# One layer of a sparse-attention decoder on eight cores: the first compression and the scores ahead of V, the transposes among V's products

## The chip, the cores and the metric

The kernel runs on one Trainium2 chip, on all 8 of its cores (two dies of four). Every core computes 64 of the 512 tokens and needs nothing from another core. The metric is the device time of the slowest core in microseconds, and the median over several runs.

## What is computed

One layer of native sparse attention with a gated MLP behind it, for 512 tokens of 1024 channels, 16 heads of 64 in 4 groups (cut to what matters):

```python
h = rmsnorm(x, attn_norm)
q, kc, vc, ks, vs, kw, vw, gate_logit = jnp.split(h @ w_in, splits, axis=-1)
gates = jax.nn.sigmoid(gate_logit).reshape(B, T, G, R, 3)
def compress(a, pos, w1, w2):          # windows of 32 tokens, stride 16
    blk = a[:, cmp_idx] + pos[None, None, :, None, :]
    return jax.nn.gelu(blk.reshape(B, n_cmp, G, CMP_BLOCK * Dh) @ w1) @ w2
k_cmp, v_cmp = compress(kc, ...), compress(vc, ...)
# three softmaxes with ALiBi: over compressed keys, selected blocks, window
o = g[..., 0:1] * o_cmp + g[..., 1:2] * o_sel + g[..., 2:3] * o_win
x = x + o @ w_out
x = x + conv_glu_mlp(rmsnorm(x, mlp_norm))
return rmsnorm(x, final_norm)
```

With 512 tokens the 16 selected blocks are all 8 blocks, so the selected branch is causal attention over everything, and so is the window of 512.

## The kernel before, in words

Every core gets its own window of 512 tokens that ends with its 64 own ones; the two tokens ahead of them are the halo of the convolution. Each engine runs one program in a fixed order by hand, with semaphores between them, so that an instruction that waits holds back all that stands behind it on its engine.

All weights come as 102 tiles of 512 KB (128 rows of 4 KB) in one list on SyncE's queue: 0 to 3 KC/VC, 4 to 11 Q, 12 to 15 the keys KS and KW, then V (`N_V`), the first layer of the compression (`N_W1`, 8 tiles, four for the keys and four for the values), the output projection (28 to 35), the MLP up (36 to 79) and down (80 to 101). A ring of 10 slots holds them: tile n goes where tile n - 10 lay, and its DMA is issued when that one is used up (`wait_used`), or, if it is one of the `SPLIT` tiles, when VectorE has made its low part (`wait_low`). The memory of the split weights and of the normed input is free once the V projection is over; from tile `first_late` on, 14 more slots (`LATE`) lie there, and SyncE waits for the last V tile before it issues the first of them. SyncE takes the list in order.

The projections of K and V run in float32r with a high and a low part. ScalarE makes the high part of a tile (`high(i)`, line 515), VectorE the low one (`lows(i)`, line 666), in a ring of three; TensorE makes three products for each block of channels.

The order of TensorE's work: KC/VC (4 tiles), Q for own and halo tokens (lines 915, 922), the gates (lines 954, 955), the keys (lines 905 to 907), V (line 1061, 96 products), then 32 steps of the compression's first layer (line 1088, 4 records to a step, 16 steps for keys and 16 for values). Within these steps stand, by `with_w1`, eight pairs of score products (`scores`, line 990, after every third step), the compressed keys (line 1028, second layer) and the halo's scores (line 998). A pair of scores fills two banks, and the next pair waits until VectorE has added the bias and taken the minimum (`masks`, line 738; `pe.wait_ge(masked, 2 * i)`). Then come the compressed scores (lines 1046, 1048), 20 units of transposes (lines 1015, 1019, 1021; four transposes to a unit, each unit then copied out by ScalarE or VectorE in turn), with the compressed values (line 1035) after the eighth, then the products of probabilities and V (line 1107), the output projection and the MLP (lines 1162, 1177 up, 1187 down).

On VectorE the order around V is `keys(1, 0)`, the low part of the second V tile, `keys(1, 1)`, the low part of the third, that of the fourth, then `masks(0, 10)`. On ScalarE it is the same V tiles' high parts, then the four copies of V out of its banks (line 600), then the exponentials.

Of the kernel before, what the change touches and what calls it, by code (L numbers as in the profile page):

```python
# [20 lines left out]
F32 = mybir.dt.float32  # L21
F32R = mybir.dt.float32r
ALU = mybir.AluOpType
# [46 lines left out]
N_V = N_KW + PAIRS  # L70
N_W1 = N_V + 4
N_OUT = N_W1 + 2 * CJ // 4
# [3 lines left out]
SPLIT = [n for n in range(N_W1) if not N_Q <= n < N_KS]  # L76
# [15 lines left out]
WARM = 24  # L92

# [71 lines left out]
def build(nc):  # L165
    x_d = nc.dram_tensor("xT", [P, KT, T], F32, kind="ExternalInput").ap()
# [11 lines left out]
    with ExitStack() as ctx:  # L178
# [26 lines left out]
        hq = sb("hq", [P, KT, Q])  # L205
        to_rows, to_halo = sb("to_rows", [Q, 2, OWN]), sb("to_halo", [Q, BRANCHES * HEADS, HALO])
# [8 lines left out]
        gate_tok, gates, gates_h = sb("gate_tok", [OWN + HTOK, GATES]), sb("gates", [P, UNITS, 3]), sb("gates_h", [BROWS, HEADS, 3])  # L215
# [153 lines left out]
        @block.sync  # L369
        def _(sp):  # L370
            def x_part(i):
                sp.dma_start(xT[:, 2 * i:2 * i + 2, :], x_d[:, 2 * i:2 * i + 2, :]).then_inc(x_in[i], 16)  # L372

            for n in range(N_END):
                s, before = slot_of(n)
                if n == 1:

                    for i in range(4):
                        x_part(i)
                elif n in (2, 3, 4):  # L380

                    sp.wait_ge(x_in[n - 1], 16)
                if before in SPLIT:

                    wait_low(sp, split_index(before))
                elif before is not None:
                    wait_used(sp, before)
                elif s == RING:

                    wait_used(sp, N_V + 3)  # L390
                sp.dma_start(slots[s][:, :], w_d[n]).then_inc(slot_in[s], 16)
                if n == N_V:
                    sp.dma_start(x1[:, :], xq_d).then_inc(own_in, 16)
                    sp.dma_start(x1h[:, :], xh_d).then_inc(own_in, 16)
                if n == N_DOWN:

                    sp.wait_ge(o_ready, PAIRS)
                    sp.dma_start(fgain[:, :], fg_d).then_inc(fgain_in, 16)
            sp.wait_ge(out_done, 1)
            sp.dma_start(out_d, result[:, :]).then_inc(stored, 16)  # L400
            sp.wait_ge(stored, 16)

        @block.gpsimd
        def _(pool):
# [17 lines left out]
            for e in range(2):  # L422
                g_.tensor_copy(to_rows[:, e, :], ident[0:Q, 0:OWN]).then_inc(const_ready, 1)
            g_.tensor_copy(to_halo[:, :, :], ident[0:Q, OWN:Q].unsqueeze(1).broadcast_to([Q, BRANCHES * HEADS, HALO])).then_inc(const_ready, 1)
# [54 lines left out]
            g_.tensor_tensor(hq[:, :, :], xT[:, :, Q0:T], vec[:, V_AGAIN:V_AGAIN + KT].unsqueeze(2).broadcast_to([P, KT, Q]), ALU.mult).then_inc(hq_done, 1)  # L479
# [22 lines left out]
        def _(act):  # L502
# [59 lines left out]
            for r, c in ((slice(0, OWN), TB), (slice(OWN, OWN + HTOK), TB + 1)):  # L562
                a.activation(gate_tok[r, :], sc[1][r, 0:GATES], ACT.Identity, scale=rstd_tok[r, c:c + 1]).then_inc(gate_copied, 1)
# [28 lines left out]
            high(i_v + 3)  # L592

# [8 lines left out]
            for t in range(TB):  # L602
                v_tokens(t)
# [52 lines left out]
        def _(dve):  # L656
# [120 lines left out]
            lows(i_v + 3)  # L777
            masks(0, 10)
            gelu_begin(0)
            factors(0)  # L780
            gelu_end(0)
            masks(10, 16)
            dve.wait_ge(cmp_ready, 1)
            for e in range(2):
                v_.tensor_copy(kc_g[half(e), :, :], bank[1][half(e), 0:P].rearrange("p (h e n) -> p h e n", e=2, n=NC)[:, :, e, :]).then_inc(cmp_done, 1)
            masks(16, PROBS)
            factors(1)
# [19 lines left out]
            gelu_begin(1)  # L807
            pt_unit(dve, v_.tensor_copy, 1, pt_dve)
            dve.wait_ge(c_exp, 1)
            v_.tensor_reduce(sums_c[:, :], pc[:, :, :], AX, ALU.add).then_inc(c_step, 1)  # L810
            gelu_end(1)
# [7 lines left out]
            for n in range(5, PROBS + 3, 2):  # L819
                pt_unit(dve, v_.tensor_copy, n, pt_dve)  # L820
                if n == 9:
                    dve.wait_ge(cmp_ready, 2)
                    v_.tensor_copy(vc[:, :], bank[0][0:NC, 0:KV]).then_inc(cmp_done, 1)
# [64 lines left out]
        def _(pe):  # L888
# [58 lines left out]
            for k in range(KT):  # L947
                own_tokens(N_Q + k, tr[0], hq[:, k, :], k == 0, k == KT - 1)
            for k in range(KT):
                halo_tokens(N_Q + k, tr[1], hq[:, k, :], k == 0, k == KT - 1)  # L950
# [16 lines left out]
            pe.wait_ge(gate_copied, 2)  # L967
            t_.matmul(sc[1][:, 64:64 + GATES], to_rows[:, :, :].rearrange("p e t -> p (e t)"), gate_tok[0:Q, :], start=True, stop=True).then_inc(gates_ready, 1)
            t_.matmul(sc[1][0:BROWS, P:P + GATES], to_halo[:, :, :].rearrange("p h t -> p (h t)"), gate_tok[0:Q, :], start=True, stop=True)\
# [31 lines left out]
            def transposes(n):  # L1001

                dst = bank_t(n)
                if n >= 4:
                    pe.wait_ge(pt_dve if n % 2 else pt_act, n // 2 - 1 + (n % 2 == 0 and n - 4 >= PROBS - 1))
                elif n == 0:
                    pe.wait_ge(masked, PROBS)
                elif n == 2:
                    pe.wait_ge(c_step, 3)
                if n < PROBS:  # L1010
# [13 lines left out]
            def compressed_keys():  # L1024
                pe.wait_ge(w2_in, 32)
                pe.wait_ge(gel_done, 2)
                for h in range(HH):
                    m = t_.matmul(bank[1][:, 0:P], w2k[:, h, :], gel[:, 0, h, :], start=(h == 0), stop=(h == HH - 1))
                m.then_inc(cmp_ready, 1)

            def compressed_values():
                pe.wait_ge(gel_done, 4)
                for g in range(GROUPS):
                    for h in range(HH):
                        m = t_.matmul(bank[0][0:NC, g * HD:(g + 1) * HD], gel[:, 1, h, g * NC:(g + 1) * NC], w2v[:, h, :], start=(h == 0), stop=(h == HH - 1))
                m.then_inc(cmp_ready, 1)
# [14 lines left out]
            pe.wait_ge(k_done, 2)  # L1051
            for i in range(4):
                s = parts(N_V + i)
                for t in range(TB):
                    if i == 0 and t == 2:
                        pe.wait_ge(k_done, 4)
                    ts = slice(t * P, (t + 1) * P)
                    for kk in range(2):
                        k = 2 * i + kk
                        for h_, w_ in ((hT_h, wh), (hT_l, wh), (hT_h, wl)):  # L1060
                            m = t_.matmul(bank[t][:, :], h_[:, k, ts], w_[:, s, 512 * kk:512 * kk + 512],  # L1061
                                          start=(k == 0 and h_ is hT_h and w_ is wh), stop=(k == KT - 1 and w_ is wl))
                    if i == 3 and t < TB - 1:
                        m.then_inc(v_ready, 1)
                    elif t == TB - 1:
                        m.then_inc(split_used, 1)

            def with_w1(step):
# [4 lines left out]
                elif step == 24:  # L1073
                    compressed_keys()
                elif step == 27:
                    halo_scores()

            for c in range(2):
                pe.wait_ge(blk_done, 2 * GROUPS * (c + 1))

                pe.wait_ge(v_done, 2 * (c + 1))
# [148 lines left out]
def weight_tiles(w_in, cmp_w1, w_out, w_up, w_down):  # L1230
# [13 lines left out]
    w_v = np.concatenate([w_in[:, :, COL_VS:COL_VS + KV], w_in[:, :, COL_VW:COL_VW + KV]], axis=2)  # L1244
    tiles += [w_v[2 * i:2 * i + 2].transpose(1, 0, 2) for i in range(4)]
    for c in range(2):
        w1 = cmp_w1[c].reshape(CJ, P, HID)
        tiles += [w1[4 * i:4 * i + 4].transpose(1, 0, 2) for i in range(CJ // 4)]
    tiles += list(w_out.reshape(HEADS, HD, D)[heads].reshape(KT, P, D))
# [42 lines left out]
```

## Time and profile before

| | |
|---|---|
| median of 3 runs | 256.92 us (255.82 to 257.19) |
| the profiled execution | 256.68 us |
| its span, slowest core | 254.8 us (cores 251.0 to 254.8) |
| TensorE busy | 239.4 us (94%) |
| VectorE, ScalarE, GpSimd busy | 98.4, 68.6, 57.0 us |
| DMA | 57.93 MB, mean 227 GB/s |

The span is the time from the first to the last instruction of the slowest core; the time of the run has 1.9 us more. A share of 94% on TensorE says that the program is mostly its sequence of products; what the other engines and the DMAs cost shows only as gaps in that sequence, as products that take longer, or as a granted clock below 1.00.

### The profile page before, as it was taken

The page shows a single profiled execution, that of the slowest core. Times are in us where ns is not written, and L with a number is a line of the kernel's source. Part 1 is how long each engine was busy: PE and PEld are TensorE (multiplying, and loading weights), DVE is VectorE, ACT ScalarE, POOL GpSimd, SP SyncE. Part 2 cuts the span into 40 slices and gives each one's busy share as a digit, 9 for nine tenths or more (in the row PEclk, how much of TensorE's full clock was granted, in tenths as well). Part 3 has the DMA queues.
Part 4 walks back from the last instruction along what each step waited for, and adds up shares of the span by engine and source line. Part 5 has one row for each costly group of instructions (what it writes and reads, how often), then busy time and mean ns, then how long its engine had stood idle before and what let it go on. Part 6 is the DMA issues. An engine that isn't in the chain of part 4 may idle for free.

```text
span 254.8 us, 3714 instructions; the slowest of 8 cores (251.0 to 254.8 us)
## 1 busy us (share of the span) xinstructions
PE 239.4 (94%) x1477; PEld 141.5 (56%) x1477; DVE 98.4 (39%) x248; ACT 68.6 (27%) x131; POOL 57.0 (22%) x111
## 2 busy tenths in 40 slices
PE   8679999999999999997959999999999999999991
PEld 8458873678888887664749643432333323253330
DVE  3463619313543101465486310200436262558002
ACT  3459012183212113655323310101020303032001
POOL 3001060005950000226580000010505051452000
PEclk9889999979999999999997999999999999999998
DMA  7999970699834202999995000699999999999921
GB/s 172 269 306 316 319 290 3 148 303 319 285 97 149 87 0 74 259 313 325 331 330 185 0 3 0 177 272 349 314 313 366 321 334 334 305 310 329 347 101 41
DMA packets 16577, 57.93 MB, mean 227 GB/s; under 512 B 1840, under 2 KB 2480, under 8 KB 16560
## 3 DMA queue, kind: packets, MB, share of 16 engines
q1 hardware_dynamic: 15840, 56.50, 69.6%
q10 hardware_dynamic: 720, 1.20, 1.6%
q8 instruction: 12, 0.20, 0.3%
q14 instruction: 5, 0.04, 0.0%
HBM read 57.43 MB, written 0.26 MB: 226 GB/s over the span
## 4 chain that ended last, share of the span: by engine, by line
PE 59%; issue 20%; POOL 7%; DMA 5%; DVE 4%; ACT 2%; SPq 1%; POOLq 0%; DVEq 0%
PE bank L1061 9%; POOL conv L473 7%; PE bank L905 6%; PE bank L915 6%; PE bank L907 5%; PE bank L906 5%; DMA slot<-weights 5%; PE bank L1088 5%; PE bank L1162 4%; PE bank L990 3%; PE bank L1107 3%; PE bank L1015 3%; PE bank L922 3%; PE bank L1177 1%; SPq L372 1%
## 5 line engine op out<-in xcount | busy, mean ns | idle before, releaser
L1162 PE MATMUL bank<-slot,hT 128*64 128x512 f32 (+1 forms) x192 | 40.7, 563 | 0.0
L905 PE MATMUL bank<-hT_h,wh 128*128 128x512 f32 x64 | 26.8, 419 | 3.7 <-DVE hT_l L679 2.3
L473 POOL TENSOR_SCALAR conv<-uT,vec 128x64 f32<-128x64 f32 x44 | 18.6, 441 | 44.0 <-ACT uT L522 44.0
L907 PE MATMUL bank<-hT_l,wh 128*128 128x512 f32 x64 | 25.9, 405 | 0.0
L906 PE MATMUL bank<-hT_h,wl 128*128 128x512 f32 x64 | 25.9, 405 | 0.0
L1162 PEld LDWEIGHTS bank<-slot,hT 128*64 128x64 f32 x192 | 12.6, 136 | 23.1 <-issue 22.2
L515 ACT ACTIVATE wh<-slot 128x1024 fp32r<-128x1024 f32 x12 | 12.7, 1056 | 45.0 <-DMA slot<-weights 25.3
L862 DVE SCALAR_TENSOR_TENSOR conv<-uT,vec,conv 128x64 f32<-128x64 f32 x88 | 21.1, 282 | 8.8 <-POOL conv L473 3.7
L666 DVE TENSOR_TENSOR wl<-slot,wh 128x1024 fp32r<-128x1024 f32 x12 | 15.6, 1303 | 21.7 <-ACT wh L515 21.7
L738 DVE CUSTOM_DVE_ANT_0 prob<-bank,bias 128x512 f32<-128x512 f32 (+1 forms) x17 | 11.1, 688 | 26.6 <-PE bank L990 24.0
L1177 PE MATMUL bank<-slot,hT2h 128*32 128x512 f32 (+1 forms) x192 | 20.1, 560 | 0.0
L1187 PE MATMUL bank<-slot,aT 128*64 128x512 f32 x88 | 19.3, 594 | 0.0
L1088 PEld LDWEIGHTS bank<-blk,slot 128*128 128x128 f32 x128 | 15.2, 191 | 7.0 <-issue 6.9
L456 POOL TENSOR_TENSOR blk<-c,vec 128x256 f32<-128x256 f32 x16 | 13.4, 880 | 24.0 <-PE bank L964 24.0
L429 POOL TENSOR_TENSOR rstd_tok<-meansq,half_pow 128x6 f32<-128x6 f32 (+2 forms) x3 | 2.6, 873 | 65.9 <-DVE meansq L840 37.4
L1088 PE MATMUL bank<-blk,slot 128*128 128x128 f32 x128 | 17.0, 282 | 0.0
L905 PEld LDWEIGHTS bank<-hT_h,wh 128*128 128x128 f32 x64 | 12.6, 198 | 7.7 <-issue 2.1
L440 POOL TENSOR_SCALAR bias<-tab 128x512 f32<-128x512 f32 (+1 forms) x9 | 6.6, 740 | 40.7 <-DVE mn L738 40.7
L527 ACT ACTIVATE prob<-prob,mn 128x512 f32<-128x512 f32 (+1 forms) x17 | 12.1, 715 | 13.0 <-DVE mn L738 13.0
L628 ACT ACTIVATE u_tok<-bank,u_factor 128x512 f32<-128x512 f32 (+1 forms) x6 | 3.9, 652 | 40.5 <-PE bank L1177 40.5
L906 PEld LDWEIGHTS bank<-hT_h,wl 128*128 128x128 f32 x64 | 12.8, 200 | 2.5
L907 PEld LDWEIGHTS bank<-hT_l,wh 128*128 128x128 f32 x64 | 12.6, 197 | 2.8
(173 smaller groups left out, 314.5 us busy)
## 6 DMA issues: line engine op xcount, KB each, us to landing
slot<-weights SPq DMA_DIRECT2D x102, 512.0 KB, 12.6
xT_s<-xT SPq DMA_DIRECT2D x4, 512.0 KB, 9.7
tab<-positions ACTq DMA_DIRECT2D x1, 673.5 KB, 11.3
x<-x_own SPq DMA_DIRECT2D x1, 256.0 KB, 7.9
fgain<-final_gain SPq DMA_DIRECT2D x1, 256.0 KB, 13.2
out<-result SPq DMA_DIRECT2D x1, 256.0 KB, 2.0
wg<-w_gate ACTq DMA_DIRECT2D x1, 192.0 KB, 8.3
w2k<-w_k ACTq DMA_DIRECT2D x1, 128.0 KB, 12.8
```

What stands on the lines that cost most here:

```text
L473: g_.tensor_scalar(conv[:, c % 2, side, b, :], uT[:, c % 2, side, b, HALO:Q], vec[:, V_TAP + 2 * 2 * FT + m:V_TAP + 2 * 2 * FT + m + 1], v ...
L666: v_.tensor_tensor(wl[:, r, :], slots[slot_of(SPLIT[i])[0]][:, :], wh[:, r, :].bitcast(F32), ALU.subtract).then_inc(dve_low, 1)
L862: v_.scalar_tensor_tensor(conv[:, c % 2, side, b, :], uT[:, c % 2, side, b, tap:tap + OWN], gain(V_TAP + tap * 2 * FT + m), conv[:, c % 2, ...
L905: t_.matmul(dst[:, :], wh[:, s, c], hT_h[:, k, :], start=(k == 0), stop=False)
L906: t_.matmul(dst[:, :], wl[:, s, c], hT_h[:, k, :], start=False, stop=False)
L907: m = t_.matmul(dst[:, :], wh[:, s, c], hT_l[:, k, :], start=False, stop=(k == KT - 1))
L915: m = t_.matmul(dst[OWN * z:OWN * z + OWN, :], h[:, HALO:Q], slots[slot_of(n)[0]][:, DH * z:DH * z + DH], start=first, stop=last)
L1061: m = t_.matmul(bank[t][:, :], h_[:, k, ts], w_[:, s, 512 * kk:512 * kk + 512], start=(k == 0 and h_ is hT_h and w_ is wh), stop=(k == KT ...
L1088: m = t_.matmul(bank[2 * c + h][:, 0:P], w, blk[:, c, m_, :, :].rearrange("p g n -> p (g n)"), start=(m_ == 0), stop=(m_ == CJ - 1))
L1162: t_.matmul(bank[c % 2][OWN * z:OWN * z + OWN, 0:w], hT2[:, k, :], side(k, z), start=(k == 0), stop=(k == KT - 1))
L1177: m = t_.matmul(bank[2 + c % 2][r:r + HTOK, 0:w], hT2h[:, k, :], side(k, z), start=(k < 2), stop=(k >= KT - 2))
L1187: m = t_.matmul(sc[0][OWN * h:OWN * h + OWN, :], aT[:, f, :], slots[slot_of(N_DOWN + f)[0]][:, 512 * h:512 * h + 512], start=(f == 0), sto ...
```

## The change

1. W1, the first layer of the compression, moves ahead of V in the list of weights and on TensorE, with the score products that stand in its steps. W1 becomes tiles 16 to 23 and V tiles 24 to 27, and `first_late` goes from 30 to 38. So V's third tile now goes into the slot of W1's first.
2. The transposes go between V's products: after each of the 16 groups of six products as many units as `V_PLACES` says (18 of 20), the last two behind V. The compressed values stand after the third group.
3. The compressed keys and values go to bank `sc[1]`, the keys one step later. On VectorE two masks move ahead of `gelu_end(0)`, `gelu_begin(1)` moves ahead of `factors(1)`, the fourth V tile's low part goes behind the compressed values' copy, that of the third stays ahead of `masks(0, 10)`. On ScalarE the fourth high part and the copies of V go among the copies of the transposes.
4. The gates are made for 128 tokens in one product for each block of channels in place of one for 64 own tokens and one for 32 of the halo; `hq` holds 128 tokens, and one instruction on ScalarE scales them.
5. The input lies in memory as four quarters of 512 KB, each in one piece; before, a quarter was 128 pieces of 4 KB that begin every 16 KB.
6. The loads of the residual rows (`x_own`, `x_halo`), which follow the first V tile in SyncE's list, come later with it.

```diff
-N_V = N_KW + PAIRS
-N_W1 = N_V + 4
-N_OUT = N_W1 + 2 * CJ // 4
+N_W1 = N_KW + PAIRS
+N_V = N_W1 + 2 * CJ // 4
+N_OUT = N_V + 4
...
+V_PLACES = [0, 1, 0, 1, 1, 1, 2, 2, 2, 2, 2, 2, 1, 1, 0, 0]
...
-    first_late = N_W1 + RING
+    first_late = N_OUT + RING
...
-    x_d = nc.dram_tensor("xT", [P, KT, T], F32, kind="ExternalInput").ap()
+    x_d = nc.dram_tensor("xT", [KT // 2, P, 2, T], F32, kind="ExternalInput").ap()
...
-                sp.dma_start(xT[:, 2 * i:2 * i + 2, :], x_d[:, 2 * i:2 * i + 2, :]).then_inc(x_in[i], 16)
+                sp.dma_start(xT[:, 2 * i:2 * i + 2, :], x_d[i]).then_inc(x_in[i], 16)
...
-            for t in range(TB):
-                v_tokens(t)
             exps(0, 10)
             gelu_tanh(0)
             exps(10, PROBS)
             act.wait_ge(c_shifted, 1)
             a.activation(pc[:, :, :], pc[:, :, :], ACT.Exp, scale=-1.0).then_inc(c_exp, 1)
             gelu_tanh(1)
-            for n in range(0, PROBS + 3, 2):
+            pt_unit(act, copy, 0, pt_act)
+            high(i_v + 3)
+            for n in range(2, PROBS, 2):
                 pt_unit(act, copy, n, pt_act)
+            for t in range(TB - 1):
+                v_tokens(t)
+            v_tokens(TB - 1)
+            pt_unit(act, copy, PROBS + 1, pt_act)
...
-            lows(i_v + 3)
             masks(0, 10)
             gelu_begin(0)
+            masks(10, 12)
+            gelu_end(0)
             factors(0)
-            gelu_end(0)
-            masks(10, 16)
+            masks(12, 16)
...
             for k in range(KT):
-                t_.matmul(sc[1][0:OWN, 0:GATES], hq[:, k, HALO:Q], wg[:, k, :], start=(k == 0), stop=(k == KT - 1))
-                m = t_.matmul(sc[1][OWN:OWN + HTOK, 0:GATES], hq[:, k, 0:HTOK], wg[:, k, :], start=(k == 0), stop=(k == KT - 1))
+                m = t_.matmul(sc[1][:, 0:GATES], hq[:, k, :], wg[:, k, :], start=(k == 0), stop=(k == KT - 1))
...
             compressed_scores()
-            for n in range(PROBS + 3):
-                if n == 8:
-                    compressed_values()
+            n_t = 0
+            for i in range(4):
+                s = parts(N_V + i)
+                for t in range(TB):
+                    if i == 0 and t == HH:
+                        pe.wait_ge(gel_copied, 2 * HH)
...
+                    if i == 0 and t == 2:
+                        compressed_values()
+                    for _ in range(V_PLACES[TB * i + t]):
+                        transposes(n_t)
+                        n_t += 1
+            for n in range(n_t, PROBS + 3):
                 transposes(n)
```

## Rows read from the trace of the kernel before

**Rows 1.** The page's first line.

```profile
span 254.8 us, 3714 instructions; the slowest of 8 cores (251.0 to 254.8 us)
```

**Rows 2.** Timeline, TensorE: start, duration, instruction, [idle before]; V to the probabilities' products.

```profile
76.69 0.39 PE L1061 MATMUL bank<-wh,hT_h 128*128 128x512 f32 x1
...
98.46 1.50 PE L1088 MATMUL bank<-blk,slot 128*128 128x128 f32 x12
...
116.94 1.13 PE L990 MATMUL bank<-kT,qT 64*128 64x512 f32 x4 [1.38 <-DVE mn L738]
...
126.84 1.10 PE L1046 MATMUL bank<-kc_g,qT 64*128 64x32 f32 x16
...
128.12 1.97 PE L1015 MATMUL bank<-ident,prob 128*128 128x128 f32 x16
133.16 3.30 PE L1015 MATMUL bank<-ident,prob 128*128 128x128 f32 x16 [3.07 <-ACT pt L522]
...
137.68 4.10 PE L1015 MATMUL bank<-ident,prob 128*128 128x128 f32 x36
...
143.43 3.78 PE L1107 MATMUL bank<-pt,v 128*64 128x264 f32 x32 [0.55 <-ACT pc_T L522]
```

**Rows 3.** Busy time by stretch: PEclk is the granted clock.

```profile
52.00:54.00 2.00, 2.00 (x7) 1.52 (x6) 0.28 (x1) 1.74 (x3) 0.00 (x0) 0.50 0.94 298
...
134.00:136.00 2.00, 2.00 (x11) 2.00 (x10) 1.74 (x5) 0.89 (x2) 0.00 (x0) 0.50 0.97 320
...
138.00:140.00 2.00, 2.00 (x21) 2.00 (x19) 1.19 (x3) 1.20 (x2) 0.00 (x0) 1.00 0.00 0
```

**Rows 4.** DMA landings of weight tiles issued from 74 to 85 us.

```profile
L391 SPq DMA_DIRECT2D slot<-weights x3: 328/328/328, 74.6 to 84.7; - x3
...
DMA to landing us min/median/max: 3.8/4.0/4.0
```

**Rows 5.** Timeline, ScalarE: tiles 0 and 1, the last V tile, a copy of V.

```profile
4.65 1.06 ACT L515 ACTIVATE wh<-slot 128x1024 fp32r<-128x1024 f32 x1 [2.00 <-DMA slot<-weights]
...
16.61 1.06 ACT L515 ACTIVATE wh<-slot 128x1024 fp32r<-128x1024 f32 x1 [0.97 <-DMA slot<-weights]
...
82.39 1.06 ACT L515 ACTIVATE wh<-slot 128x1024 fp32r<-128x1024 f32 x1 [4.38 <-PE bank L1061]
...
98.66 0.69 ACT L600 ACTIVATE v<-bank,rstd_tok 128x512 f32<-128x512 f32 x1 [0.67 <-PE bank L1061]
```

**Rows 6.** Timeline, VectorE: the last V tile's low part, the first mask.

```profile
83.49 1.23 DVE L666 TENSOR_TENSOR wl<-slot,wh 128x1024 fp32r<-128x1024 f32 x1 [4.21 <-ACT wh L515]
101.06 0.69 DVE L738 CUSTOM_DVE_ANT_0 prob<-bank,bias 128x512 f32<-128x512 f32 x1 [16.35 <-PE bank L990]
```

**Rows 7.** Timeline, TensorE: the gates, the first key product, and the mean squares.

```profile
30.00 0.95 PE L936 MATMUL bank<-ones,sq 128*128 128x1 f32 x8
...
48.39 0.32 PE L954 MATMUL bank<-wg,hq 128*64 128x48 f32 x2
...
52.11 0.80 PE L905 MATMUL bank<-hT_h,wh 128*128 128x512 f32 x1
```

**Rows 8.** DMA landings of the five weight tiles issued from 159 us.

```profile
L391 SPq DMA_DIRECT2D slot<-weights x5: 328/371/669, 159.8 to 162.2; - x5
...
DMA to landing us min/median/max: 4.5/9.3/10.8
```

**Rows 9.** Busy time by stretch: the last two columns are the DMAs' share and GB/s.

```profile
165.00:185.00 20.00, 20.00 (x120) 6.59 (x120) 3.95 (x17) 1.87 (x3) 4.40 (x11) 1.00 1.00 311
185.00:205.00 20.00, 20.00 (x124) 6.84 (x118) 7.41 (x31) 4.34 (x8) 4.26 (x11) 1.00 0.99 333
```

**Rows 10.** DMA landing of the last weight tile.

```profile
L391 SPq DMA_DIRECT2D slot<-weights x1: 418/418/418, 228.1 to 228.1; - x1
...
DMA to landing us min/median/max: 17.5/17.5/17.5
```

**Rows 11.** Timeline, TensorE: the MLP's down projection, 20 of 22 tiles.

```profile
231.31 17.39 PE L1187 MATMUL bank<-slot,aT 128*64 128x512 f32 x80
```

More of the change, by code:

```diff
@@ L75 @@
 N_END = N_DOWN + FT
-SPLIT = [n for n in range(N_W1) if not N_Q <= n < N_KS]
+SPLIT = [n for n in range(N_OUT) if not N_Q <= n < N_KS and not N_W1 <= n < N_V]
 WHOLE = [n for n in range(N_END) if n not in SPLIT]
@@ L204, in build @@
         halves, quarters = sb("halves", [P, P]), sb("quarters", [P, P])
-        hq = sb("hq", [P, KT, Q])
-        to_rows, to_halo = sb("to_rows", [Q, 2, OWN]), sb("to_halo", [Q, BRANCHES * HEADS, HALO])
+        hq = sb("hq", [P, KT, P])
+        to_rows, to_halo = sb("to_rows", [P, 2, OWN]), sb("to_halo", [P, BRANCHES * HEADS, HALO])
         rstd = sb("rstd", [P, T])
@@ L214, in build @@
         kc_g, vc = sb("kc_g", [P, PAIRS, NC]), sb("vc", [NC, KV])
-        gate_tok, gates, gates_h = sb("gate_tok", [OWN + HTOK, GATES]), sb("gates", [P, UNITS, 3]), sb("gates_h", [BROWS, HEADS, 3])
+        gate_tok, gates, gates_h = sb("gate_tok", [P, GATES]), sb("gates", [P, UNITS, 3]), sb("gates_h", [BROWS, HEADS, 3])
         gel, gel2 = sb("gel", [P, 2, HH, P]), sb("gel2", [P, 2, HH, P])
@@ L561, in _ @@
             act.wait_ge(gate_ready, 1)
-            for r, c in ((slice(0, OWN), TB), (slice(OWN, OWN + HTOK), TB + 1)):
-                a.activation(gate_tok[r, :], sc[1][r, 0:GATES], ACT.Identity, scale=rstd_tok[r, c:c + 1]).then_inc(gate_copied, 1)
+            a.activation(gate_tok[:, :], sc[1][:, 0:GATES], ACT.Identity, scale=rstd_tok[:, TB - 1:TB]).then_inc(gate_copied, 1)
             act.wait_ge(c2_done, 2 * GROUPS)
@@ L590, in gelu_tanh @@
                 a.activation(gel2[:, c, :, :], gel2[:, c, :, :], ACT.Tanh, scale=GELU_C).then_inc(gel_tanh, 1)
-            high(i_v + 3)
             def v_tokens(t):
@@ L806, in _ @@
             v_.tensor_tensor(pc[:, :, :], pc[:, :, :], mn_c[:, :].unsqueeze(2).broadcast_to([P, UNITS, NC]), ALU.subtract).then_inc(c_shifted, 1)
-            gelu_begin(1)
+            gelu_end(1)
             pt_unit(dve, v_.tensor_copy, 1, pt_dve)
+            dve.wait_ge(cmp_ready, 2)
+            v_.tensor_copy(vc[:, :], sc[1][0:NC, KV:2 * KV]).then_inc(cmp_done, 1)
+            lows(i_v + 3)
             dve.wait_ge(c_exp, 1)
             v_.tensor_reduce(sums_c[:, :], pc[:, :, :], AX, ALU.add).then_inc(c_step, 1)
-            gelu_end(1)
             pt_unit(dve, v_.tensor_copy, 3, pt_dve)
@@ L1009, in transposes @@
                     pe.wait_ge(c_step, 3)
+                elif n == 3:
+                    pe.wait_ge(cmp_done, 3)
                 if n < PROBS:
@@ L1027, in compressed_keys @@
                 for h in range(HH):
-                    m = t_.matmul(bank[1][:, 0:P], w2k[:, h, :], gel[:, 0, h, :], start=(h == 0), stop=(h == HH - 1))
+                    m = t_.matmul(sc[1][:, P:2 * P], w2k[:, h, :], gel[:, 0, h, :], start=(h == 0), stop=(h == HH - 1))
                 m.then_inc(cmp_ready, 1)
@@ L1034, in compressed_values @@
                     for h in range(HH):
-                        m = t_.matmul(bank[0][0:NC, g * HD:(g + 1) * HD], gel[:, 1, h, g * NC:(g + 1) * NC], w2v[:, h, :], start=(h == 0), stop=(h == HH - 1))
+                        m = t_.matmul(sc[1][0:NC, KV + g * HD:KV + (g + 1) * HD], gel[:, 1, h, g * NC:(g + 1) * NC], w2v[:, h, :], start=(h == 0), stop=(h == HH - 1))
                 m.then_inc(cmp_ready, 1)
@@ L1049, in compressed_scores @@
                 m.then_inc(comp_ready, 1)
[L1051 to L1066, printed above, removed]
             def with_w1(step):
@@ L1072, in with_w1 @@
                     scores(step // 3)
-                elif step == 24:
+                elif step == 25:
                     compressed_keys()
@@ L1092, in _ @@
             compressed_scores()
-            for n in range(PROBS + 3):
-                if n == 8:
-                    compressed_values()
+            n_t = 0
[4 more added lines that the diff above has]
+                        pe.wait_ge(gel_copied, 2 * HH)
+                    ts = slice(t * P, (t + 1) * P)
+                    for kk in range(2):
+                        k = 2 * i + kk
+                        for h_, w_ in ((hT_h, wh), (hT_l, wh), (hT_h, wl)):
+                            m = t_.matmul(bank[t][:, :], h_[:, k, ts], w_[:, s, 512 * kk:512 * kk + 512],
+                                          start=(k == 0 and h_ is hT_h and w_ is wh), stop=(k == KT - 1 and w_ is wl))
+                    if i == 3 and t < TB - 1:
+                        m.then_inc(v_ready, 1)
+                    elif t == TB - 1:
+                        m.then_inc(split_used, 1)
+                    if i == 0 and t == 2:
[4 more added lines that the diff above has]
+            for n in range(n_t, PROBS + 3):
                 transposes(n)
@@ L1243, in weight_tiles @@
     tiles += [pair(w_in, c + P * h) for c in (COL_KS, COL_KW) for h in range(PAIRS)]
-    w_v = np.concatenate([w_in[:, :, COL_VS:COL_VS + KV], w_in[:, :, COL_VW:COL_VW + KV]], axis=2)
-    tiles += [w_v[2 * i:2 * i + 2].transpose(1, 0, 2) for i in range(4)]
     for c in range(2):
@@ L1248, in weight_tiles @@
         tiles += [w1[4 * i:4 * i + 4].transpose(1, 0, 2) for i in range(CJ // 4)]
+    w_v = np.concatenate([w_in[:, :, COL_VS:COL_VS + KV], w_in[:, :, COL_VW:COL_VW + KV]], axis=2)
+    tiles += [w_v[2 * i:2 * i + 2].transpose(1, 0, 2) for i in range(4)]
     tiles += list(w_out.reshape(HEADS, HD, D)[heads].reshape(KT, P, D))
@@ L1283 @@
         window = padded[OWN * c:OWN * c + T]
-        in_maps.append({**shared, "xT": np.ascontiguousarray(window.reshape(T, KT, P).transpose(2, 1, 0)),
+        in_maps.append({**shared, "xT": np.ascontiguousarray(window.reshape(T, KT // 2, 2, P).transpose(1, 3, 2, 0)),
                         "x_own": np.ascontiguousarray(window[T - OWN:].reshape(OWN, 2, DH).transpose(1, 0, 2).reshape(P, DH)),
```

24 lines of the change are left out of this document (11 added, 13 removed).

## Prediction

> **What bounds the kernel now.** I read the page first: the slowest core's span is 254.8 us [rows 1], with TensorE busy for 94% of it, so the first view to trust is TensorE's timeline, where only gaps and slow spells can be won. Between the first V product and the first product of probabilities lie 66.7 us (76.69 to 143.43) [rows 2]. In it the reader should see two gaps, 1.38 us in the scores and 3.07 us in the transposes, and behind the second a slow spell: 16 transposes take 3.30 us there and 1.97 us just before [rows 2], while the granted clock is 0.50, the lower of its two levels (1.2 in place of 2.4 GHz) [rows 3]. There is an earlier spell of this kind behind the gates (0.50 at 52 to 54 us) [rows 3].
>
> The second view is that of the DMAs. The start waits for them: ScalarE takes tile 0 at 4.65 us and tile 1, behind four quarters of the input, only at 16.61 us [rows 5]. And in the MLP they run full, at 311 to 333 GB/s [rows 9], which is 1.57 to 1.69 us for a tile of 524,288 bytes; I take 1.64. The down projection uses a tile in 17.39 / 20 = 0.87 us [rows 11], nearly twice as fast, and lives on what was fetched ahead. The last tile lands at 228.1 + 17.5 = 245.6 us [rows 10]; its products begin at about 231.31 + 17.39 - 0.87 = 247.8 us [rows 11]. Only 2.2 us of reserve are left.
>
> **The input in quarters.** From tile 0 to tile 1 five loads (four quarters and the tile) take 16.61 - 4.65 = 12.0 us, 2.4 us each [rows 5]. Five tiles that lie in one piece anyway, issued after a pause, land from 159.8 + 4.5 = 164.3 to 162.2 + 10.8 = 173.0 us, 2.2 us for each further one [rows 8]. By that pace the gain is 5 x 0.2 = 1.0 us; if the layout does nothing, it is 0. I take 0.5. The Trainium skill (DMA: Bandwidth & Descriptors, "Latency and other measured facts") reports slower copies where the rows of a tile are spaced by large powers of two, from 512 KiB on, and advises contiguous tiles; no run here shows that for 16 KiB. A layout effect of that kind is a rival below.
>
> **The gates.** Now 32 records run from 48.39 to 52.11 us, 3.7 us [rows 7]. After the change it is 16, each with a full load of 128 columns. The nearest rows: eight records with 128 columns take 0.95 us, 0.12 each, in the mean squares [rows 7], and twelve of W1 take 1.50 us, 0.125 each [rows 2]. So 1.9 us, gain 1.8 (1.6 to 2.1). The slow spell behind them costs 1.0 us in one row alone, 2 us at half the clock [rows 3]; with half as many small products ahead of it I take it as gone, with 0 as the other end. The larger `hq` and the one copy on ScalarE are far from any wait: `hq` is made long before Q ends.
>
> **W1 and the scores ahead of V.** The products are the same: 126.84 - 98.46 = 28.4 us, less the gap of 1.38 [rows 2], is 27.0. The new order on VectorE (two masks ahead of the end of the first gelu) should leave 0.3 of that gap.
>
> But the move brings a new wait, and it decides the case. V's third tile is now tile 26, in the slot of tile 16, W1's first. Its DMA can only be issued once TensorE has done the first four steps of W1. And `lows(i_v + 2)` still stands ahead of `masks(0, 10)` on VectorE. So: the second pair of scores waits for the first two masks, these stand behind the low part of tile 26, that waits for its high part, and that for the landing. Counted from W1's start: three steps at 0.5 (four records of 0.125), a pair of scores 1.1 and the fourth step 0.5 release the slot at 3.1 us. A tile alone on the queue lands 3.8 to 4.0 us after its issue [rows 4]: 7.1. From the start of the high part to the end of the low one are 83.49 + 1.23 - 82.39 = 2.3 us [rows 5, 6]: 9.4. Two masks of 0.69 [rows 6]: 10.8. TensorE stands there since 4.1 us (two more steps). **It stalls for 6.7 us** (6.4 to 7.3). Nothing covers it: all of TensorE's later work is behind the waiting product.
>
> Tile 24, whose low part stands ahead of the keys that the scores need, is eleventh in a queue that starts as Q's slots come free, at about 46 us (Q ends at 48.39 [rows 7]); with 4.5 us for the first and 1.64 to 2.2 for each further tile it lands at 67 to 72, its parts are made 2.3 us later, and the first scores want the keys at about 75. The residual rows now follow it, ahead of tile 25. What is late here disappears in the stall, which ends at about 84.
>
> An idle of 3.07 us brought a slow spell that cost 1.3 us on the transposes alone [rows 2], and 1.7 with a share of the value products behind them (1.2 us, from 136.46 to 137.68). Here the idle is twice as long. I charge 1.7, with 0 and twice that as bounds.
>
> **Transposes among V's products.** V's products take 98.46 - 76.69 = 21.8 us [rows 2]. To these come 18 units of transposes at 1.97 / 4 = 0.49 (or 4.10 / 9 = 0.46, the unhurried rows) [rows 2], 8.8 us, and 0.9 for the compressed values (between 0.7 and the 1.2 of the slow spell). Copies of about 0.6 to 0.7 us on two engines are hidden by the 1.4 us of six products between places. The fourth V tile's low part is due only for the last quarter of V. Behind V stand the last copy of V, 0.69 [rows 5], and one of the transposes behind it, 0.6: 1.4 us with the hand-over.
>
> The Trainium skill (TensorE: Matmul & The Clock Gate, "Part 4: PE-mode transpose") says that transposes don't count as activity for the clock, which speaks against mixing them with V. The trace does not agree: at 138 to 140 us, among 36 transposes, the clock is 1.00 [rows 2, 3]. By the rule V's stretch would be slow; that is a rival below.
>
> Stretch after: 27.3 + 6.7 + 1.7 + 1.3 (compressed scores, 126.84 to 128.12) + 21.8 + 8.8 + 0.9 + 1.4 = 69.9 us against 66.7 now, **+3.2**.
>
> **What comes late behind it: the prefetch.** The 14 slots that lie over the split weights open when V ends. Now that is at 98.5 us, 45 us ahead of the products of probabilities; after the change it is 1.4 us ahead of them. At V's end nothing beyond tile 37 can be on its way. Tile 38 lands 4.5 us later [rows 8], and 63 tiles and half a one (the final gain) at 1.64 follow: the last lands 4.5 + 104.1 = 108.6 us after V's end. TensorE wants it 247.8 - 143.43 = 104.4 us after its products of probabilities begin [rows 2, 11], so 105.8 after V's end. The queue never runs dry in between, since slots come back at TensorE's pace ahead of it. **Tail: +2.8 us**; at 1.57 us a tile it is 0, at 1.69 it is 6.
>
> **Sum.** 254.8 - 0.5 - 1.8 - 1.0 + 3.2 + 2.8 = 257.5 us of span. The profiled execution had 256.68 us for 254.8, 1.9 more: 259.4. It was 0.2 below the median of 256.92, so **259.6 us**, 1.0% slower. About 0.5% (1.3 us) is what a measurement of this kernel can tell from no change.
>
> **The rivals.**
> - *The stall isn't there.* If the masks do not have to wait for tile 26, 6.7 and 1.7 fall away: 251.2 us, faster. It decides from a stall with its slow spell of under 4.4 us in place of 8.4 (then below 255.6). For it: the tail of W1 and V leaves much free. Against it: each link of the chain is an in-order engine, and the landing alone takes 3.8 us [rows 4] where TensorE has 1 us of work.
> - *The tail is hidden*, the DMAs making up 2.8 us with a queue that is always full: 256.8 us, the same. For it: 333 GB/s in one stretch [rows 9]. Against it: 311 in another.
> - *The input's layout held the start back.* Then its loads run at the 1.64 of a full queue: five in 8.2 in place of 12.0 us, 3.8 in place of 0.5 won: 256.3 us, the same. Against it: tiles in one piece need 2.2 us after a pause [rows 8].
> - *Transposes lower the clock.* Then 72 products of V, in the places that hold most units, take about twice their 0.23 us, +16, and 18 units cost a third of a microsecond more each (3.30 against 1.97 for four) [rows 2], +6: about 282 us.
>
> **How the numbers follow.** Chances: my forecast 0.62, no stall 0.08, hidden tail 0.15, input 0.10, slow transposes 0.05. The predicted time is that of the first. Its own range, with the bounds of the slow spells, the tail and the input, is 257 to 263. For 8 in 10 I go down to 256, which takes in the hidden tail and the input, and leave out the missing stall, the slow transposes and the ends where several bounds fall together. Slower (above 258.2): 0.58 of the first, 0.02 of the tail, 0.02 of the input, 0.05 of the last, 0.67. Same: 0.03, 0.12 and 0.07, with rounding 0.22. Faster: 0.08, and 0.03 where bounds of those fall together, 0.11.
>
> **What would show it.** In the profile after: an idle of about 6.7 us on TensorE in front of the third and fourth score product, ended by a mask of VectorE that stands behind a low part; tile 26 landing 4 us after the fourth step of W1; a granted clock of 0.50 behind it; gates of 1.9 us; V and 18 units in some 31 us at a clock of 1.00; SyncE issuing tile 38 at V's end, and DMA waits of TensorE in the last tiles of the down projection. The prediction is wrong if the second pair of scores starts at once, or if the down projection never waits.

## The result and the profile after

The changed kernel takes 259.58 and 260.25 us; the kernel before takes 256.82 us (median of 5, 255.00 to 257.19). The ratio is 1.0149 (95% interval 1.0114 to 1.0184): slower by 1.5%. Three more executions of the changed kernel (274.83 to 280.36 us), one of experiment 3 (281.00) and one of experiment 6 (288.51) are left out of times and ratios, because cores of one die, or of both, show a lower granted clock in them and take longer.

The profiled execution has 260.25 us. The first line of its page, which answers to [rows 1]:

```profile
span 258.5 us, 3681 instructions; the slowest of 8 cores (252.0 to 258.5 us)
```

TensorE's timeline of the slowest core, core 7 (start, duration, instruction, idle before it), answers to [rows 2, 7]. First the gates, the first key product, W1 with its first scores:

```profile
47.92 1.99 PE L957 MATMUL bank<-wg,hq 128*128 128x48 f32 x16
49.73 0.48 PE L908 MATMUL bank<-hT_h,wh 128*128 128x512 f32 x1
...
72.91 1.50 PE L1075 MATMUL bank<-blk,slot 128*128 128x128 f32 x12
74.33 1.13 PE L992 MATMUL bank<-kT,qT 64*128 64x512 f32 x4
75.39 1.60 PE L1075 MATMUL bank<-blk,slot 128*128 128x128 f32 x12
83.64 2.08 PE L992 MATMUL bank<-kT,qT 64*128 64x512 f32 x4 [6.64 <-DVE mn L741]
85.65 2.93 PE L1075 MATMUL bank<-blk,slot 128*128 128x128 f32 x12
88.51 1.38 PE L992 MATMUL bank<-kT,qT 64*128 64x512 f32 x4
89.82 1.60 PE L1075 MATMUL bank<-blk,slot 128*128 128x128 f32 x12
```

The gates are 1.8 us long (47.92 to 49.73) in place of 3.7. Then the second pair of scores stands still for 6.64 us, and behind it twelve products of W1 take 2.93 us in place of 1.50, and a pair of scores 2.08 in place of 1.13. The busy time by stretch, which answers to [rows 3], gives the reason for the slow products: PEclk, the third column from the end, is 0.50 there. In the last row, behind the gates, it is 1.00 where the kernel before had 0.50. (Columns: stretch, its length, the busy time and count of PE, PEld, DVE, ACT and POOL, then PEclk, the DMAs' share, GB/s.)

```profile
78.00:80.00 2.00, 0.00 (x0) 0.00 (x0) 0.00 (x0) 0.00 (x0) 0.00 (x0) 1.00 0.65 227
82.00:84.00 2.00, 0.36 (x2) 0.36 (x4) 1.58 (x5) 0.99 (x3) 0.00 (x0) 0.56 0.01 4
84.00:86.00 2.00, 2.00 (x5) 0.50 (x4) 0.23 (x1) 0.53 (x2) 0.00 (x0) 0.50 0.00 0
86.00:88.00 2.00, 2.00 (x11) 2.00 (x11) 1.08 (x4) 1.50 (x4) 0.82 (x2) 0.50 0.00 0
88.00:90.00 2.00, 2.00 (x8) 0.97 (x8) 0.06 (x1) 0.02 (x1) 0.54 (x1) 0.74 0.63 195
112.00:142.00 30.00, 29.30 (x177) 24.15 (x176) 11.93 (x23) 8.48 (x16) 6.00 (x9) 1.00 0.24 88
52.00:54.00 2.00, 2.00 (x11) 1.65 (x10) 1.04 (x1) 1.98 (x4) 0.00 (x0) 1.00 1.03 324
```

From 78 to 80 us no engine does anything. What they all wait for stands on SyncE's queue, the answer to [rows 4]: tile 26, issued at 76.1 us, lands 3.9 us later. It is the only one issued then.

```profile
L393 SPq DMA_DIRECT2D slot<-weights x1: 328/328/328, 76.1 to 76.1; - x1
...
DMA to landing us min/median/max: 3.9/3.9/3.9
```

ScalarE and VectorE behind it, the answer to [rows 5, 6]: the high part waits for the DMA, the low part for the high one, and the first mask starts when the low part ends.

```profile
80.05 1.06 ACT L517 ACTIVATE wh<-slot 128x1024 fp32r<-128x1024 f32 x1 [8.50 <-DMA slot<-weights]
```

```profile
81.14 1.23 DVE L669 TENSOR_TENSOR wl<-slot,wh 128x1024 fp32r<-128x1024 f32 x1 [7.34 <-ACT wh L517]
82.28 0.68 DVE L741 CUSTOM_DVE_ANT_0 prob<-bank,bias 128x512 f32<-128x512 f32 x1
```

V with the transposes, and the products of probabilities, in TensorE's timeline again. V begins at 110.60 us, and the products of probabilities at 144.30:

```profile
110.60 0.50 PE L1090 MATMUL bank<-wh,hT_h 128*128 128x512 f32 x1
...
116.16 1.08 PE L1039 MATMUL bank<-w2v,gel 128*32 128x64 f32 x16 [0.70 <-DVE gel L778]
...
142.66 0.39 PE L1090 MATMUL bank<-wl,hT_h 128*128 128x512 f32 x1
...
144.30 2.89 PE L1114 MATMUL bank<-pt,v 128*64 128x264 f32 x24 [0.68 <-ACT pc_T L524]
```

And the end, the answer to [rows 11]: the down projection waits for its last six tiles.

```profile
232.18 12.24 PE L1194 MATMUL bank<-slot,aT 128*64 128x512 f32 x56
244.92 1.08 PE L1194 MATMUL bank<-slot,aT 128*64 128x512 f32 x4 [0.51 <-DMA slot<-weights]
...
251.28 1.08 PE L1194 MATMUL bank<-slot,aT 128*64 128x512 f32 x4 [0.17 <-DMA slot<-weights]
```

The six idles add up to 1.5 us (0.51, and five of 0.17 to 0.21), yet from the start of its first record to the start of its last the projection takes 22.05 us here and 19.25 before, 2.8 more. The rest is in the records: the four products of a tile that comes alone take 1.08 us, where a tile in the row took 0.87, and 6 x 0.21 are 1.3. A sum of waits misses this part.

Core 2 of before against core 7 of after, both the slowest:

| stretch | before | after | difference |
|---|---|---|---|
| up to the gates | 48.39 | 47.92 | -0.47 |
| gates to the end of the keys | 28.30 | 24.99 | -3.31 |
| W1 or V to the products of probabilities | 66.74 | 71.39 | +4.65 |
| down projection, start of the first record to start of the last | 19.25 | 22.05 | +2.80 |
| sum | | | +3.67 |

254.8 + 3.67 is 258.5, the span.

### The profile page after: what moved, and what is told of

It reads as the page before. It is cut to its first block, busy times and chain, and to the rows that moved or that the text cites. A ratio compares the mean times of both kernels' runs of the same rounds, so it can differ in the third digit from the quotient of the medians.

```text
span 258.5 us, 3681 instructions; the slowest of 8 cores (252.0 to 258.5 us)
## 1 busy us (share of the span) xinstructions
PE 239.3 (93%) x1461; PEld 139.0 (54%) x1461; DVE 97.1 (38%) x248; ACT 67.9 (26%) x130; POOL 56.5 (22%) x111
## 4 chain that ended last, share of the span: by engine, by line
PE 55%; issue 22%; POOL 7%; DMA 6%; DVE 5%; ACT 3%; SPq 0%; POOLq 0%; DVEq 0%
POOL conv L475 7%; PE bank L1090 7%; PE bank L918 5%; PE bank L908 5%; PE bank L1075 5%; PE bank L909 5%; PE bank L910 5%; DMA xT_s<-xT 4%; PE bank L1169 4%; PE bank L992 3%; PE bank L1114 3%; PE bank L925 3%; PE bank L1019 3%; DMA slot<-weights 2%; PE bank L1184 1%
## 5 line engine op out<-in xcount | busy, mean ns | idle before, releaser
L908 PE MATMUL bank<-hT_h,wh 128*128 128x512 f32 x64 | 25.7, 401 | 2.9 <-DVE hT_l L682 2.6
L909 PE MATMUL bank<-hT_h,wl 128*128 128x512 f32 x64 | 25.0, 391 | 0.0
L910 PE MATMUL bank<-hT_l,wh 128*128 128x512 f32 x64 | 25.0, 390 | 0.0
L1194 PE MATMUL bank<-slot,aT 128*64 128x512 f32 x88 | 20.6, 601 | 1.5 <-DMA slot<-weights 1.5
L1075 PEld LDWEIGHTS bank<-blk,slot 128*128 128x128 f32 x128 | 16.4, 204 | 7.8 <-issue 7.7
L1075 PE MATMUL bank<-blk,slot 128*128 128x128 f32 x128 | 18.3, 296 | 0.0
L458 POOL TENSOR_TENSOR blk<-c,vec 128x256 f32<-128x256 f32 x16 | 12.4, 816 | 20.6 <-PE bank L966 20.6
L992 PE MATMUL bank<-kT,qT 64*128 64x512 f32 x32 | 10.2, 718 | 6.8 <-DVE mn L741 6.6
L1194 PEld LDWEIGHTS bank<-slot,aT 128*64 128x64 f32 x88 | 5.6, 136 | 15.3 <-issue 8.6
L1090 PE MATMUL bank<-wh,hT_h 128*128 128x512 f32 x32 | 13.8, 432 | 0.0
```

The costliest lines, as they stand in the source:

```text
L908: t_.matmul(dst[:, :], wh[:, s, c], hT_h[:, k, :], start=(k == 0), stop=False)
L909: t_.matmul(dst[:, :], wl[:, s, c], hT_h[:, k, :], start=False, stop=False)
L910: m = t_.matmul(dst[:, :], wh[:, s, c], hT_l[:, k, :], start=False, stop=(k == KT - 1))
L992: m = t_.matmul(tr[e][:, :], qT[half(e), j:j + 2, :].rearrange("p j t -> p (j t)"), kT[b][half(e), h, :], start=True, stop=True)
L1075: m = t_.matmul(bank[2 * c + h][:, 0:P], w, blk[:, c, m_, :, :].rearrange("p g n -> p (g n)"), start=(m_ == 0), stop=(m_ == CJ - 1))
L1194: m = t_.matmul(sc[0][OWN * h:OWN * h + OWN, :], aT[:, f, :], slots[slot_of(N_DOWN + f)[0]][:, 512 * h:512 * h + 512], start=(f == 0), sto ...
```

## The experiments

**1. The low part of tile 26 behind the masks.** VectorE makes the low parts of V's third and fourth tile after the first gelu and its masks, ScalarE the high parts after the exponentials; nothing else of the change is touched.

```diff
-            highs(i_v + 1, i_v + 3)
+            high(i_v + 1)
...
             pt_unit(act, copy, 0, pt_act)
-            high(i_v + 3)
+            highs(i_v + 2, i_v + 4)
...
-            lows(i_v + 2)
             masks(0, 10)
...
-            lows(i_v + 3)
+            lows(i_v + 2, i_v + 3)
```

> The changed kernel with one edit: the high and the low part of V's third tile (tile 26) are made with those of the fourth, behind the copy of the first transposes, so that no mask stands behind them. Theory of the stall: the idle of 5.8 to 6.8 us at the second score pair goes, and with it the slow spell behind it (2.8 us on the slowest core), 259.9 to about 250.5 us, 0.975 of before; the wait for DMAs in the down projection stays at 1 to 3 us, since V's end and the prefetch behind it move together. Rival, the masks are late for another reason (keys, biases, the clock): the idle stays over 3 us and the time over 256 us. Rival, the tail takes back what the stall gives: the wait for DMAs grows to 6 us or more and the time stays over 255 us.

Measured: 251.97 us (251.78 to 252.23), against 256.29 of the kernel before, run beside it; ratio 0.9830 (0.9808 to 0.9852). TensorE's timeline of its slowest core, at the place where the changed kernel stood still:

```profile
72.61 1.50 PE L1074 MATMUL bank<-blk,slot 128*128 128x128 f32 x12
74.04 1.13 PE L991 MATMUL bank<-kT,qT 64*128 64x512 f32 x4
75.10 1.60 PE L1074 MATMUL bank<-blk,slot 128*128 128x128 f32 x12
76.63 1.13 PE L991 MATMUL bank<-kT,qT 64*128 64x512 f32 x4
```

and the stretch of two microseconds that had a PEclk of 0.50:

```profile
84.00:86.00 2.00, 2.00 (x13) 1.11 (x12) 0.69 (x3) 1.25 (x4) 1.36 (x2) 1.00 0.51 201
```

Only 0.14 us of idle are left at that place, and the stall and the low clock are gone together, on all eight cores. From W1's start to V's start are 28.46 us (72.61 to 101.07); the changed kernel needs 37.69 (72.91 to 110.60). The difference of 9.23 is the stall, 6.64 - 0.14 = 6.50, and 2.73 of slow products. Of these 9.2 us some 8 show in the time (259.9, the mean of the two runs of the changed kernel, against 252.0): the place of this low part decided the sign. The rest was given back in the tail, the wait at the very end, which is longer here:

```profile
222.67 12.24 PE L1193 MATMUL bank<-slot,aT 128*64 128x512 f32 x56
235.44 1.08 PE L1193 MATMUL bank<-slot,aT 128*64 128x512 f32 x4 [0.54 <-DMA slot<-weights]
237.31 1.08 PE L1193 MATMUL bank<-slot,aT 128*64 128x512 f32 x4 [0.79 <-DMA slot<-weights]
```

The down projection takes 23.24 us on this core, 4.0 more than 19.25, where 1 to 3 were expected, and 2.4 more in the mean over the cores (1.3 in the changed kernel). That is most of the 1.5 us by which the time missed the expected 250.5. V's end to the last landing is 106.2 to 109.4 us, and was 105.4 to 108.2. Why the DMAs were that little slower was not pursued.

**2. Four tiles fewer.** The last four down tiles are not loaded, and TensorE uses the four before them twice.

```diff
-            for n in range(N_END):
+            for n in range(N_END - 4):
...
-                wait_tile(pe, N_DOWN + f)
+                n = N_DOWN + (f if f < FT - 4 else f - 4)
+                wait_tile(pe, n)
...
```

> The changed kernel without the loads of the last four tiles of the down projection; its last four products use the four tiles before them again, so part of the down weights is left out. Theory of the tail: the DMAs end 6.4 us earlier, the down projection takes its undisturbed 19.25 us on every core in place of 19.3 to 22.1, and the slowest core wins up to 2.8 us: 259.9 to about 257.3 us. The stall of 6 us stays. Rival, the down projection is slow for another reason (clock, activations late): nothing moves, 259.9 us.

Measured: 257.61 us (257.25 to 258.30), ratio 1.0052 (1.0032 to 1.0072). On the slowest core the down projection is nearly free of waits, and the stall in the scores stays (5.9 to 6.5 us over the cores):

```profile
231.74 17.74 PE L1195 MATMUL bank<-slot,aT 128*64 128x512 f32 x80
```

So 259.9 - 257.6 = 2.3 us of the time are the late tiles. On three cores the projection is still 0.35 to 1.0 us longer, for tiles 96 and 97, the last two that are loaded. The tail is real and small, and the stall has nothing to do with it.

**3. The gates alone**, put into the kernel before (the larger `hq` and the one copy on ScalarE with them).

```diff
...
-                t_.matmul(sc[1][0:OWN, 0:GATES], hq[:, k, HALO:Q], wg[:, k, :], start=(k == 0), stop=(k == KT - 1))
-                m = t_.matmul(sc[1][OWN:OWN + HTOK, 0:GATES], hq[:, k, 0:HTOK], wg[:, k, :], start=(k == 0), stop=(k == KT - 1))
+                m = t_.matmul(sc[1][:, 0:GATES], hq[:, k, :], wg[:, k, :], start=(k == 0), stop=(k == KT - 1))
...
```

> The kernel before with the gates for 128 tokens alone. Theory: the gates take 1.9 to 2.0 in place of 3.7 us and all that follows comes 1.8 us earlier; cores that fell to the lower clock behind the gates may win 1.2 us more; 256.8 to about 254.7 us. Rival, the time is taken back by a later wait (ScalarE's copy of the gates, the tile for KW): the keys end less than 1 us earlier, 256 us or more.

Measured: 253.91 us (253.26 to 255.10), ratio 0.9917 (0.9889 to 0.9946), 2.1 us won by the ratio.

```profile
49.22 1.99 PE L953 MATMUL bank<-wg,hq 128*128 128x48 f32 x16
51.03 0.48 PE L904 MATMUL bank<-hT_h,wh 128*128 128x512 f32 x1
```

The gates take the same 1.8 us, and from the gates to the end of the keys all eight cores need 24.98 us, as in the changed kernel. Before, cores 2 and 3 alone had the low clock behind the gates and needed 28.3; they were the two slowest. Here none has it. The other profiles agree: with 32 products in the gates (before and experiment 4) 4 of 16 cores have the low clock behind them, with 16 products (the changed kernel and experiments 1 to 3 and 5 to 7) none of 56.

**4. The input in contiguous quarters alone**, put into the kernel before.

```diff
...
-                sp.dma_start(xT[:, 2 * i:2 * i + 2, :], x_d[:, 2 * i:2 * i + 2, :]).then_inc(x_in[i], 16)
+                sp.dma_start(xT[:, 2 * i:2 * i + 2, :], x_d[i]).then_inc(x_in[i], 16)
...
```

> The kernel before with the input in four contiguous quarters alone. Theory: 0.5 us (0 to 1.0) earlier at the second KC/VC tile, 256.3 us, not to be told from no change. Rival, the spacing of 16 KB holds the loads back: 3 us or more earlier, 253.5 us. Rival, no effect at all: the last quarter is used at the same time in the mean of the cores.

Measured: 256.18 us, ratio 0.9997 (0.9978 to 1.0016). The first product of the second weight tile comes at 17.63 us in the mean over the cores, at 18.35 before, with 16.4 to 20.0 between the cores of one execution. Whatever the layout gives is under what a measurement of the time can tell.

**5. Late slots opened piece by piece**, on top of experiment 1. Each V tile that is used up frees its two blocks of the normed input's parts. The 14 late slots are laid so that the first two need only V's first tile, four more the second, four the third, and four the last.

```diff
+LATE_PLACES = [6, 10, 7, 11, 0, 3, 8, 12, 1, 4, 9, 13, 2, 5]
+LATE_FROM = {RING: 0, RING + 2: 1, RING + 6: 2, RING + 10: 3}
...
-                elif s == RING:
+                elif s in LATE_FROM:
...
-                    wait_used(sp, N_V + 3)
+                    wait_used(sp, N_V + LATE_FROM[s])
...
```

> The kernel without the stall, and the 14 late slots opened while V runs: two when V's first tile is used up, four after the second, four after the third, four at V's end, each in memory that V no longer reads. Theory of the tail: up to ten tiles are fetched before V ends, the down projection takes 19.25 us again on every core in place of 20.0 to 23.2, and the slowest core loses its wait of 4.0 us at the end: 252.0 to about 248.5 us, 0.969 of before. Rival, transfers during V slow V's products or the transposes down (memory ports, clock): V and its transposes take over 1 us longer than 32.1 us and the time stays at 250 us or more.

Measured: 248.18 us (248.07 to 250.51), ratio 0.9725 (0.9688 to 0.9762) to 255.78 of the kernel before, run beside it. SyncE issues 16 tiles between 112.1 and 135.0 us, 12 of them before V's end (133.6 on this core); in experiment 1 it issued none from 113.1 us to V's end at 133.5. The down projection takes 19.25 us on every core. The rival is refuted: from its start to its end V with its transposes takes 32.4 to 32.5 us on every core, here as in experiment 1, though the DMAs now run during it.

```profile
L396 SPq DMA_DIRECT2D slot<-weights x16: 327/433/1187, 112.1 to 135.0; - x16
```

```profile
222.75 17.39 PE L1196 MATMUL bank<-slot,aT 128*64 128x512 f32 x80
```

**6. All transposes behind V**, on top of experiment 5: `V_PLACES` is all zero, ScalarE and VectorE copy V first and the transposes after it.

```diff
-V_PLACES = [0, 1, 0, 1, 1, 1, 2, 2, 2, 2, 2, 2, 1, 1, 0, 0]
+V_PLACES = [0] * 16
...
```

> The kernel with the slots opened early, with all 20 units of transposes behind V's products in place of 18 among them (the values stay among them). It tells what holding the transposes among V is worth by itself, with V behind the scores in both. Theory of the changed kernel: the units wait for copies on two engines, 0.45 to 0.5 us each as in the kernel before, so TensorE works as long, and only the copy of the last unit and the first one's wait are added: 0.5 to 2 us slower than the kernel with the slots, about 249.5 us; what the change won there came from V standing between the probabilities and their transposes. Rival, the interleaving itself is the gain: 4 us or more slower, with a gap of 3 us and a lower clock in the transposes as before.

Measured: 247.98 us (247.86 to 248.34), ratio 0.9705 (0.9675 to 0.9736), not to be told from experiment 5; the 0.5 to 2 us of loss that were expected did not come.

```profile
126.04 7.54 PE L1016 MATMUL bank<-ident,prob 128*128 128x128 f32 x68
133.51 1.05 PE L1020 MATMUL bank<-ident,pc 128*32 128x128 f32 x8
135.23 3.78 PE L1111 MATMUL bank<-pt,v 128*64 128x264 f32 x32 [0.55 <-ACT pc_T L527]
```

From V's start to the products of probabilities are 33.6 us (101.63 to 135.23), and 33.7 with the transposes among V. Before, the transposes had an idle of 3.07 us and a low clock [rows 2, 3]; here 68 of them run in 7.54 us without either. Mixing the two adds nothing. What the transposes gain comes from V standing between the scores and them. Before, ScalarE's first copies of transposes stood behind the tanh of the second gelu, which waited for VectorE (the rows are of before); here that tanh starts at 105.33 us, 20 us ahead of the first transpose:

```profile
132.20 0.42 ACT L590 ACTIVATE gel<-gel 128x256 f32<-128x256 f32 x1 [1.95 <-DVE gel L768]
132.52 1.07 ACT L522 ACTIVATE pt<-bank 128x512 f32<-128x512 f32 x2
```

The busy time of 126 to 134 us shows PEclk at 1.00 too:

```profile
126.00:134.00 8.00, 8.00 (x74) 7.67 (x73) 5.54 (x8) 5.74 (x11) 0.00 (x0) 1.00 1.02 321
```

**7. The compressed values one group later**, on top of experiment 5.

```diff
-                    if i == 0 and t == 2:
+                    if i == 0 and t == 3:
                         compressed_values()
```

> The kernel with the slots opened early, with the compressed values one group of products later, where the gelu that they wait for has ended. Theory: the gap of 0.7 us in front of them goes and 0.7 us is won, about 247.8 us, near what a measurement can tell. Rival, the gap only moves to the next wait (the copy of the values ahead of the fourth unit): no change.

Measured: 247.34 us (247.07 to 248.53), ratio 0.9683 (0.9649 to 0.9716). The values had waited 0.74 us for the gelu in experiment 5; here they start without an idle, and the stretch from V to the products of probabilities is 32.84 us in place of 33.73.

```profile
106.74 1.08 PE L1041 MATMUL bank<-w2v,gel 128*32 128x64 f32 x16 [0.74 <-DVE gel L780]
```

```profile
108.57 1.08 PE L1041 MATMUL bank<-w2v,gel 128*32 128x64 f32 x16
```

The first row is of experiment 5, the second of this one. The 0.84 us between the medians agree with the stage, though the intervals of the two ratios overlap, so that the row shows this gain and the time alone does not. This version has the lowest time, 3.2% under the kernel before, with every part of the change in it.

## Why the prediction was right, step by step

The forecast of 259.6 us was met (259.58 and 260.25), and for the reasons given: the stall, the slow spell behind it and the late prefetch. Four terms were mis-sized, with errors of both signs.

- **The stall: right.** 6.7 predicted, 6.64 measured on the slowest core and 5.8 to 6.75 on the others. The chain holds link by link, counted from W1's start at 72.91: tile 26 issued at 3.2 (predicted 3.1), landed at 7.1 (7.1), its low part done at 9.5 (9.4), TensorE on again at 10.7 (10.8). Experiment 1 takes this one link out, and the stall goes. The rival without a stall is refuted for the changed kernel; its 251.2 us are close to the 252.0 of experiment 1.
- **The slow spell behind it: under-sized.** Charged 1.7 us, measured 2.73 (experiment 1), within the bounds of 0 and 3.4; 0.3 of this is given back, since the rest of the old gap that I left in the sum isn't there. On the other cores, reckoned in the same way, it cost 1.7 to 3.1 us. I priced it by one core's spell, which was half as long. At the lower level a PEclk of 0.90, 0.50 and 0.75 in three stretches of 2 us (132 to 138 us of before) is 0.4 + 2.0 + 1.0 = 3.4 us; in the changed kernel 0.56, 0.50, 0.50 and 0.74 are 1.8 + 2.0 + 2.0 + 1.0 = 6.8 us, of which 1.4 fall into the idle.
- **The transposes among V: right in cost, with one wait left out.** V's stretch to the probabilities took 33.7 us against 21.8 + 8.8 + 0.9 + 1.4 = 32.9. The difference is the 0.70 us for which the values wait for the gelu, a wait that the sum had not asked about; experiment 7 removes it. I had followed the moved products and not what the moved values need. What the mixing itself is worth the prediction did not ask; by experiment 6 it is nothing.
- **Transposes and the clock: the rival is refuted.** From 112 to 142 us, with units of transposes among V's products, the granted clock is 1.00, and so it is in experiment 6 through 68 transposes in a row (7.54 us), where an idle of 3.07 us was enough for the lower level on seven of eight cores before. The row that the prediction had for this, 138 to 140 us of before, could not decide it, since the values' products stand just ahead of it. The rule of the Trainium skill (TensorE: Matmul & The Clock Gate, "Part 4: PE-mode transpose"), that transposes in TensorE's transpose mode don't count as activity for the clock, is not borne out by these traces, as far as the kernel's transposes run in that mode, which the traces don't show; the measurement decides.
- **The tail: right.** +2.8 predicted, +2.80 measured on the slowest core, 0 to 2.8 over the cores. The last tile landed 108.2 us after V's end (predicted 108.6): tile 38 took 5.0 us rather than 4.5, and the rest 1.62 us each rather than 1.64. The landing alone made 2.6 of the 2.80; the rest is the longer record of a tile that comes alone, which the sum didn't have. The hit is luck in part: 1.64 was picked from 1.57 to 1.69, and the ends give 0 and 6 us. Experiment 2 shows that the tail is worth 2.3 us of the time, experiment 5 that it comes from the late opening. The hidden tail is refuted. The row of tile 38, in the answer for 143.1 us:

```profile
L393 SPq DMA_DIRECT2D slot<-weights x1: 327/327/327, 143.1 to 143.1; - x1
...
DMA to landing us min/median/max: 5.0/5.0/5.0
```

- **The gates: right**, 1.8 predicted, 1.81 measured. The slow spell behind them went, as taken, and was worth 1.5 us on the slowest core, not 1.0. In whole runs the two give 2.1 (experiment 3), less than 3.3: six of the eight cores had no spell to lose there, and their spans were up to 253.2 us, against 254.8 of the slowest.
- **The input: right, within what can be told.** 0.5 taken, 0.47 between the two slowest cores, which are different ones, nothing measurable in the time (experiment 4). In the mean over the cores the gates begin 0.65 us earlier (47.10 after 47.75), with up to 2.1 us between the cores of one execution, so that the near hit says little. The rival of 3.8 us is refuted. The Trainium skill (DMA: Bandwidth & Descriptors, "Latency and other measured facts") warns of rows spaced by large powers of two from 512 KiB on; at the 16 KB of this input no cost shows (ratio 0.9997).

The errors add up: the spell behind the stall +1.0, the rest of the old gap -0.3, V's stretch +0.8 (0.7 of it the values' wait), the spell behind the gates -0.5. That is +1.0 to the predicted span of 257.5, and 258.5 was measured; the other execution, of 259.58 us, has a span of 257.8. That the time was met within 0.7 us is luck in part: the slow spell alone differs by 1.4 us from core to core.

## What to carry to other kernels

When a step moves in an in-order schedule, follow its slots and its consumers too: the tile that now falls into the moved step's slot is issued later, and whatever stands behind that tile's preparation on another engine, here the masks, is late with it. Memory that a moved step frees opens later, and a prefetch that ran just ahead of its use becomes a wait at the very end; opening it piece by piece as the step runs (experiment 5) bought that back. Before crediting an interleaving with a gain, try the same order without it (experiment 6).

## What was not expected of the hardware

The low clock that goes with an idle of 6.64 us began before TensorE was on again: the stretch from 78 to 80, fully idle, still shows 1.00, that from 82 to 84 already 0.56, and the products start at 83.64. All eight cores have such a spell, of 6.8 us each; 0.7 to 3.7 us of it lie in the idle, and only the rest costs. The length of the idle alone doesn't set the spell. In the kernel before, the idle ahead of the transposes is 3.07 us on all eight cores; six have 3.4 us at the lower level behind it, core 1 has 6.8 and core 0 none (the first row is of core 0, the second of core 1):

```profile
130.96 1.97 PE L1015 MATMUL bank<-ident,prob 128*128 128x128 f32 x16 [3.07 <-ACT pt L522]
130.34 3.68 PE L1015 MATMUL bank<-ident,prob 128*128 128x128 f32 x16 [3.07 <-ACT pt L522]
```

From V to the products of probabilities these two cores need 65.1 and 67.9 us, the others 66.7 to 66.8. What decides it no run here shows, so a price read from one core's spell is one draw among several.

Behind the gates the same low clock came on two of eight cores before, and in no core with half as many products there (experiment 3). Four products of 512 columns on a tile that arrives alone take 1.08 us, and 0.87 in a row, which makes a late tile dearer than its idle.
